# Recurrent stage: the transposed inverse is updated by VectorE as it leaves PSUM, in place of an identity product and a copy on ScalarE

### Which function is being tuned?

```python
def rwkv7_scan(r, w, k, v, a, b, state, reverse, with_out):
    ...
    def step(s, inp):
        rt, wt, kt, vt, at, bt = inp
        sa = jnp.einsum('bhij,bhj->bhi', s, at)
        s = s * wt[:, :, None, :] + sa[..., None] * bt[:, :, None, :] + vt[..., None] * kt[:, :, None, :]
        y = jnp.einsum('bhij,bhj->bhi', s, rt) if with_out else None
        return s, y
    state, ys = lax.scan(step, state, tuple(time_major(t) for t in (r, w, k, v, a, b)), reverse=reverse)
```

### What does the change do?

The identity product is dropped, the increment of X is written to PSUM on its own at each level, ScalarE's copy of X is dropped, and VectorE adds the increment to X in SBUF, for each lane right after it has added that lane's increment to Y.

```diff
                     mm.then_inc(s_yr[l], 1)
                     if k < HALF_LEVELS - 1:
-                        if k == 1:
-                            for c in range(2):
-                                nc.tensor.matmul(banks[l][cs(c), 2, :], small(C2_ID)[cs(c), :],
-                                                 X[l][cs(c), :, :].rearrange("p a b -> p (a b)"), start=True, stop=False,
-                                                 skip_group_check=True)
                         for m in range(M8):
                             for c in range(2):
                                 mm = nc.tensor.matmul(banks[l][other(m, c), 2, m * CH:m * CH + CH], T_of(l, m)[other(m, c), :],
-                                                      X[l][other(m, c), m, :], start=False, stop=(k == HALF_LEVELS - 2),
-                                                      skip_group_check=True)
+                                                      X[l][other(m, c), m, :], start=True, stop=True)
                         mm.then_inc(s_xr[l], 1)
...
                             if k == 3:
                                 exps(i + 1)
-                        if k < HALF_LEVELS - 1:
-                            for l in range(2):
-                                copy(X[l][:, :, :], banks[l][:, 2, :], s_xr[l], s_xc[l])
                         if nxt:
...
                             if k:
                                 v.tensor_tensor(pair(Y[l][:, :, :]), banks[l][:, 0:2, 256:512], pair(Y[l][:, :, :]), ALU.add)\
                                     .then_inc(s_yc[l], 1)
+                                if k < HALF_LEVELS - 1:
+                                    take(s_xr[l])
+                                    v.tensor_tensor(X[l][:, :, :], heads(banks[l][:, 2, :]), X[l][:, :, :], ALU.add)\
+                                        .then_inc(s_xc[l], 1)
                             else:
```

### Where does the old version spend its time?

The page is one execution under the profiler, slowest core; times in us unless marked ns, Lnnn a source line. Parts: engine busy times, 40 slices in busy tenths (PEclk is TensorE's granted clock), DMA queues, the critical chain, the costliest instruction groups (busy, mean ns, idle before and its releaser), DMA issues. The chain is left out here.

```text
span 3608.5 us, 95079 instructions
## 1 busy us (share of the span) xinstructions
PE 3112.7 (86%) x42406; PEld 2242.3 (62%) x42406; DVE 1452.6 (40%) x2335; ACT 898.5 (25%) x1523; POOL 298.1 (8%) x236
## 2 busy tenths in 40 slices
PE   5978879998887888787897976676999999999996
PEld 3855558887565676674786866543566566666653
DVE  3355653333763554556565765524111111111111
ACT  2114322222223343332343542201011000111100
POOL 0021200000411132230000104000000000000000
PEclk7989889999898999997998987887999999999998
DMA  7242432222143101003653430222999999999993
GB/s 288 82 158 77 155 140 85 101 96 93 38 155 123 50 21 38 34 4 125 233 187 121 166 115 3 101 102 94 399 404 406 408 407 405 406 405 406 409 405 139
DMA packets 220724, 684.11 MB, mean 190 GB/s; under 512 B 26096, under 2 KB 51184, under 8 KB 187712
## 3 DMA queue, kind: packets, MB, share of 16 engines
q1 hardware_dynamic: 190288, 647.72, 46.8%
q10 hardware_dynamic: 30192, 32.77, 2.7%
HBM read 659.46 MB, written 20.97 MB: 189 GB/s over the span
## 5 line engine op out<-in xcount | busy, mean ns | idle before, releaser
L3480 PE MATMUL experts_psum_gu<-ring,experts_x 128*32 128x256 f32 x9216 | 507.9, 381 | 16.6 <-ACT experts_x L3524 16.6
L3480 PEld LDWEIGHTS experts_psum_gu<-ring,experts_x 128*32 128x32 f32 x9216 | 295.6, 110 | 219.8 <-ACT experts_x L3524 16.9
L3584 DVE TENSOR_TENSOR experts_gate<-experts_psum_gu,experts_bias 128x768 f32<-128x768 f32 x32 | 30.6, 957 | 864.4 <-PE experts_psum_gu L3480 864.4
L3503 PE MATMUL experts_psum_down<-experts_weights,experts_hiddenT 128*32 128x256 f32 x6144 | 339.0, 380 | 4.3 <-ACT experts_hiddenT L3532 4.3
L3503 PEld LDWEIGHTS experts_psum_down<-experts_weights,experts_hiddenT 128*32 128x32 f32 x6144 | 199.5, 110 | 137.9 <-issue 6.3
L818 PE MATMUL mlp_psum_bank<-mlp_x_high,mlp_w_high 128*128 128x512 f32 (+1 forms) x512 | 174.8, 341 | 12.8 <-DVE xT_rounded L322 12.8
L3528 ACT ACTIVATE experts_sigmoid<-experts_gate 128x768 f32<-128x768 f32 x32 | 27.0, 843 | 615.5 <-DVE experts_gate L3586 615.5
L296 DVE TENSOR_TENSOR ring_rounded<-ring,mlp_w_high 128x1024 fp32r<-128x1024 f32 x128 | 156.7, 1225 | 51.3 <-ACT mlp_w_high L291 51.3
L818 PE MATMUL mlp_psum_bank<-xT_rounded,mlp_w_high 128*128 128x512 f32 (+1 forms) x512 | 175.4, 342 | 0.0
L818 PE MATMUL mlp_psum_bank<-mlp_x_high,ring_rounded 128*128 128x512 f32 (+1 forms) x512 | 173.6, 339 | 0.0
L3480 PE MATMUL experts_psum_gu<-xT,experts_x 128*32 128x256 f32 x3072 | 171.6, 379 | 0.0
(11 more groups left out here) (729 smaller groups left out, 5761.9 us busy)
## 6 DMA issues: line engine op xcount, KB each, us to landing
ring<-in_w_gu SPq DMA_DIRECT2D x186, 1024.0 KB, 18.9
experts_weights<-in_w_down SPq DMA_DIRECT2D x128, 1024.0 KB, 20.7
ring<-in_ada_w SPq DMA_DIRECT2D x36, 2048.0 KB, 9.0
ring<-in_mlp_w SPq DMA_DIRECT2D x32, 2048.0 KB, 7.9
xT<-in_w_gu SPq DMA_DIRECT2D x64, 1024.0 KB, 20.3
ring<-in_w_in SPq DMA_DIRECT2D x12, 2048.0 KB, 7.6
ring<-in_ab_w_in SPq DMA_DIRECT2D x6, 2048.0 KB, 9.1
ring<-in_w_rkv SPq DMA_DIRECT2D x6, 2048.0 KB, 8.4
```

Of the source, the lines that this page charges most:

```text
L3480: mm = nc.tensor.matmul(pg[o, q, gr, :], x, w[:, c:c + C], start=(u == 0 and gr != 1), stop=(u == U - 1), skip_group_check=True)
L3503: mm = nc.tensor.matmul(pd[o, gr, :], hidT[:, ch, gr, GROUP * v:GROUP * v + GROUP], w[:, ch, C * c:C * c + C], start=(v == 0 and ch == 0 a ...
L3584: v.tensor_tensor(gt[:, :, :], pg[:, 0, 0:GROUPS, :], rep(bias[:, 0, :], GROUPS), ALU.add).then_inc(s_bg, 1)
```

### How fast was the old version?

| | |
|---|---|
| time of three executions | 3612.41 us median (3611.96, 3612.41, 3616.03) |
| span of the profiled execution (the page has no other time for it) | 3608.5 us |
| recurrent stage, 1130 to 1645 us of the span | 515 us |
| busy in that stage: PE, DVE, ACT, POOL | 425.11, 269.47, 195.72, 136.16 us |
| granted TensorE clock in that stage | 0.98 of full speed |

### What happened to the run time?

Run time went up by 0.58%.

The change made the kernel slower: 3633.89 us (median of four runs, 3626.38 to 3638.61) against 3613.47 us before (four runs, 3611.96 to 3616.03). The ratio is 1.0058, 95% interval 1.0041 to 1.0076, so 20.4 us by the medians, and above the predicted range.

What follows compares the result with a forecast made beforehand. TensorE sets the recurrent stage's pace, waiting in two places for VectorE and ScalarE. Terms +10 - 1 - 1.5 = +7.5 us, about 3 us absorbed by issue gaps: 3617 us, range 3605 to 3624.

Steps and rivals of the forecast that it cites:

- The forecast for these seven steps: Recurrent stage: 10 us lost over four steps with a latent next step, 1 us gained over three without a bonus.
- the pricing of that preparation: VectorE between levels 1 and 2: the next step's preparation starts behind lane 1's X add; no lengthening of it was priced.
- the gain on level 1: TensorE, level 1: dropped identity products save 0.86 us per lane, 1.7 us a step, 14 us over eight if all arrives.
- what the X adds of levels 3 and 4 cost: Steps preparing a bonus: level 3's extra adds cost 0.8 us via exponential and T copy, scaling behind level 4 another 0.8.
- a step that prepares a bonus: Four steps whose next is latent, VectorE already late: 2.5 us lost each, 10 us in all.
- the wait for the scaling behind level 4: Behind level 4, in steps preparing a bonus: the scaling adds 0.8 us.
- The steps without a bonus: Three steps where VectorE idles 5.03 us before level 3: gain shrinks to about 0.3 us each, 1 us in all.
- the last step: Eighth step of the recurrent stage, with nothing to prepare: keeps a gain of about 1.5 us.
- ScalarE's copies: ScalarE loses 64 copies, taken to be off the path.
- The issue gaps: TensorE's own gaps behind the levels: expected to absorb about 3 us of the summed 7.5 us loss.

### Why was the prediction too low?

**The main cause, as measured.** Moving X's way out of PSUM to VectorE makes VectorE's in-order list the pace-setter of the recurrent stage. With that move alone, the identity product kept, the stretch of seven steps (from the first step's first VectorE operation to the eighth's) grew from 453.6 to 488.1 us and the kernel took 3650.50 us against 3610.64 us before. Taking out the identity product alone, with VectorE's list untouched, made it faster, 3601.47 us. The change is both: 476.8 us of stretch, 23.2 us more, and 20.4 us more in the time. The forecast for these seven steps was 9 us more.

Where the loss lies is shown below, summed over the seven steps, in us (one profiled execution each). VectorE prepares the next step's keys just ahead of level 2's Y; the solve is what follows level 5. In the third column of numbers GpSimd's mask product for level 3 is cut to 2 of 64 columns, in the last TensorE repeats some products in its waits:

| part of a step | before | after | after, small mask product | after, some repeats |
|---|---|---|---|---|
| level 1's first Y add to level 3's | 102.4 | 111.3 | 96.6 | 112.2 |
| from there to the solve | 92.6 | 111.0 | 110.9 | 103.4 |
| the rest (behind the solve, and ahead of level 1's first Y add) | 258.6 | 254.4 | 255.8 | 261.0 |

**Half of the 23.2 us is a collision between VectorE and GpSimd.** The preparation's three operations on keys took 1.2, 1.2 and 2.2 us before; after the change they take 2.3, 2.2 and 1.2 to 2.2 us, because they now start at the same moment as GpSimd's pair of mask products for level 3, where they had started 1.7 us ahead of it; the third is long where it meets another mask product. With the level-3 pair cut to 2 of 64 columns, the stretch fell by 13.5 us after the change and by 1.9 us in the kernel before. The Trainium skill, page "SBUF — State Buffer", section "Who interferes with whom", says that a VectorE operation with two SBUF inputs contends with a GpSimd operation that reads SBUF; the same page's section "Summary: rules for kernel authors" says that of such two the one issued second is blocked until the other has finished. The trace agrees: an operation of 1.21 us takes 2.28 us when a mask product of 1.3 us starts 0.07 us ahead of it.

**The step that failed** is the pricing of that preparation. The prediction let VectorE's lateness swallow the gain on level 1 and put level 2's Y where it was; that takes for granted that the preparation, which now begins behind the last X add, keeps its length of 4.6 us. It gave a longer preparation no term. In the step that was walked through, the preparation took 6.6 us, and counted from level 1's first Y add, level 2's Y came 1282.89 - 1273.24 = 9.65 us later after the change and 1284.09 - 1276.51 = 7.58 us later before: 2.1 us lost where none was expected. Three of the seven steps lost 2.1 us so, the other four 1.1 us.

**A second term was mis-sized: what the X adds of levels 3 and 4 cost between level 3's Y and the solve.** The forecast was 1.6 us in each of the four steps that prepare a bonus, and nothing named in the three others. Measured are 2.0 to 3.5 us in every one of the seven, 18.4 us together (111.0 against 92.6), and the small mask product leaves that as it is (110.9). Part of it is the lower clock, below.

**What was right: in which order the loss builds up.** For a step that prepares a bonus the forecast was 0.9 us more by level 3's Y, 1.7 us by the products of level 4 and 2.5 us by the solve. Counted in the same way, the step walked through lost 2.5, 2.9 and 5.3 us (17.13 against 14.66, 22.50 against 19.55, 33.20 against 27.86 us). Beyond the 2.1 us of the collision, the first two points added 0.4 and 0.5 us, below the forecast. The last, the wait for the scaling behind level 4, was 2.4 us in place of 0.8. About 1.2 us of that is lane 0's part of level 4 at the lower clock (from its first product to its X leaving PSUM 1298.62 - 1295.74 = 2.88 us, before 1297.72 - 1296.06 = 1.66 us), another 0.3 us lane 1's, and 0.9 us the X add of lane 1 ahead of the scaling.

**The steps without a bonus do not gain.** The forecast had them 0.3 us shorter each, 1 us in all, since VectorE had 5.03 us to spare ahead of level 3's Y. From one step's first VectorE operation to the next one's, the three of them are 61.2, 74.0 and 62.2 us long after the change and 61.3, 68.4 and 59.9 us before: 7.9 us lost. The four that do prepare a bonus lost 15.2 us, where 10 us was forecast. With the small mask product these four lose 11.1 us and the three others gain 1.5 us. That is close to the forecast, but by luck: without the collision the gain up to level 3's Y (96.6 against 102.4 us) is larger than forecast and makes up for the larger loss behind it. Nor did the last step, which prepares nothing, keep its 1.5 us: from its first VectorE operation to the start of its last it took 57.8 us against 54.0 us before; why stays open.

**The lower clock follows from VectorE's waits and has a part of its own.** The prediction had no term for it. After the change the granted clock drops from 2.4 to 1.2 GHz in short stretches, most of them behind TensorE waits of 2 to 2.8 us, and the mean over the seven steps falls from 0.98 to 0.95. The Trainium skill, page "TensorE: Matmul & The Clock Gate", section "What's actually happening", says that the default state is throttled and activity releases the throttle, which fits those drops. With products repeated in those waits the mean was 0.99 and the stretch still 476.4 us; with fewer repeats 0.97 and 476.5 us. So it is not the main cause. But with fewer repeats no lower clock was left between level 3's Y and the solve, where the change had 27 us of it, and that part fell by 7.6 us, of the 18.4 us lost there; the rest of the steps, in which nothing was changed, grew by 6.6 us. Whether those microseconds would reach the end in a kernel without the repeats stays open: the more repeats, the more TensorE stood in issue gaps (up to 2.0 us each).

**ScalarE's copies were not all off the path**, where the prediction priced their removal at nothing. Before the change, level 3's T copy had to wait behind a copy of X, a table load and the decay:

```profile
1286.29 0.58 ACT L2102 COPY rwkv_X<-rwkv_psum_lane 128x512 f32<-128x512 f32 x1 [0.81 <-PE rwkv_psum_lane L1901]
1286.89 1.28 ACT L2079 ACT_TABLE_LOAD   x1
...
1288.18 0.18 ACT L2079 ACTIVATE rwkv_chunk_decay<-rwkv_psum_lane 128x16 f32<-128x16 f32 x1
1288.27 1.07 ACT L2135 COPY rwkv_T<-rwkv_psum_lane 128x512 f32<-128x512 f32 x2
```

After it the table load falls into an earlier wait, and TensorE's 7.1 us of waiting for the decay are gone. What that gained was not run by itself; it did not outweigh VectorE.

**The issue gaps** were to absorb about 3 us. Behind the solve three of the seven steps did get shorter, by 1.8 to 2.6 us. But in two of those three the kernel before had spent 6.8 us each at the lower clock there, so nothing was shown to be absorbed.

### What carries over to other kernels?

Before work is moved to an engine, follow that engine's list through a whole step: what stands behind the new work, what it will then run beside, and which later wait hangs on it. An operation's time is read from the place where it will run: the same operation of the preparation took 1.2 or 2.2 us according to whether a GpSimd mask product ran beside it. Where a change has two halves that can be done one by one, price and run each: here taking out the product alone gave 9 us and the move to VectorE alone cost 40 us.

### What did the runs show of the hardware?

- Two 1.2 us VectorE operations with two SBUF inputs became 2.3 and 2.2 us long by starting together with GpSimd's two mask products of 1.3 us each, which themselves took 3.48 us for the pair in place of 2.5. A shift of less than 2 us in the start made the difference.
- Repeating small products kept the granted clock up (0.99 against 0.95) but was not free: ahead of the T products TensorE stood 11.7 us in all, up to 2.0 us at a time, for nothing that the profile shows, against 2.1 us without the repeats.
